# Attention: GpSimd's subtractions for the output weights, split into pieces of 256 columns

## The chip, the cores and the metric

The kernel runs on one core of a Trainium2 chip. The metric is the device time of one execution in microseconds (us), and of several runs the median counts. TensorE is PE (its weight loads are PEld), VectorE is DVE, ScalarE is ACT, GpSimd is POOL, and SyncE, which starts most DMAs, is SP.

## The reference

The reference sends 256 latent tokens of 1024 channels, with 256 context tokens beside them, through four layers. Each layer has a token mixer (attention, Hyena, S5, FNet, in this order) and a SwiGLU channel mixer. Here only the end of the attention layer matters: 8 heads, blocks of 128 queries, a softmax over the keys, and a product of the heads' outputs with `w_o` (1024x1024).

```python
s = jnp.concatenate([s_ctx, s_lat], axis=-1).astype(jnp.float32) * scale
p = jax.nn.softmax(s, axis=-1).astype(vl.dtype)
return jnp.einsum('bhqk,bkhd->bqhd', p[..., :C], vc) + jnp.einsum('bhqk,bkhd->bqhd', p[..., C:], vl)
...
o_lat = jnp.moveaxis(o, 0, 1).reshape(B, L, H * MLA_V) @ w_o
```

## The kernel before, in words

Every engine has a program of its own, put together stage by stage, and semaphores join them. The large matrix products are made of three: a matrix is split into a part in a rounded format (`hi`) and what is left over (`lo`), and the method `product` (lines 951 to 955) adds `hi*hi`, `hi*lo` and `lo*hi`. The class `Split` splits the weights. A panel of 256 output columns lies in one of two ring slots as 8 blocks of 256 columns, 2048 columns on 128 partitions. It is split in two halves of 1024 columns: `round` (line 910, ACT) copies a half to `hi`, and `remain` (line 915) waits for that and subtracts, `lo = w - hi`. Both have their result in SBUF, and `remain` has two inputs there. In most places DVE makes this subtraction. For the first two of the four panels of `w_o` it is GpSimd, in `Mla.gpsimd` (lines 1227 to 1236): two panels by two halves, so four calls of `remain`.

The order of the work around them is written out by hand, in the attention's loop over 32 units (8 heads, and for each head two latent query blocks over 512 keys and two context query blocks over 256 keys). For each unit:

- PE makes the scores three units ahead (`scores`, lines 1322 to 1328), turns the probabilities by four or two transposes (`weigh`, line 1337), and multiplies them with the values one unit behind (`values`, line 1348). Its order is `weigh(u)`, `scores(u+3)`, `values(u-1)`, and then in every second unit a piece of the modulation's matrix product (line 397), whose weights SP loads into `mod_ring`.
- ACT makes the exponentials and their sums (line 1453), copies out the head output of two units earlier (line 1447), and in the units 8, 12, 16 and 20 (`WO_AT`) it rounds one half of a `w_o` panel (line 910).
- DVE makes the reciprocal of the sums (line 1520) and scales the probabilities in SBUF, 512 or 256 columns (line 1522). Then come a small subtraction (line 1514), the maximum of the scores two units ahead (lines 1505 and 1507) and the copy of the turned probabilities out of PSUM (line 1529).
- GpSimd does nothing but the four subtractions. Each waits for its rounding; the next comes four units later.

The semaphore `w_split_ready` counts the halves that are split. For the four halves in question it releases the later matrix product with `w_o`, SP's load of the next panel into the ring slot (line 213), and DVE's own subtractions for the last two panels.

Of the kernel before, what the change touches and what calls it, by code (L numbers as in the profile page):

```python
# [16 lines left out]
F32 = mybir.dt.float32  # L17
F32R = mybir.dt.float32r
ACT = mybir.ActivationFunctionType
ALU = mybir.AluOpType  # L20
# [35 lines left out]
SPLIT = 2  # L56
# [43 lines left out]
def build(nc, A, out, layers=(0, 1, 2, 3)):  # L100
    ctx = ExitStack()
    with ctx:
# [3 lines left out]
        def sem(name):  # L106
            return ctx.enter_context(nc.semaphore(name))
# [121 lines left out]
        class Setup:  # L229
# [36 lines left out]
            def gpsimd(self, pool):  # L266
                nc.gpsimd.memset(silu_c[:, :, :], 0.0).then_inc(silu_zeroed, 1)
                nc.gpsimd.memset(ones[:, :], 1.0).then_inc(consts_set, 1)
                nc.gpsimd.memset(ident[:, :], 0.0).then_inc(consts_set, 1)
                nc.gpsimd.memset(eps, EPS).then_inc(consts_set, 1)  # L270
                nc.gpsimd.memset(sel[:, :, :], 0.0).then_inc(consts_set, 1)
                pool.wait_ge(consts_set, 4)
                nc.gpsimd.affine_select(out=ident[:, :], in_=ident[:, :], compare_op=ALU.not_equal, fill=1.0, base=0,
                                        pattern=[[-1, P]], channel_multiplier=1).then_inc(consts_set, 1)
                nc.gpsimd.affine_select(out=sel[:, :, :], in_=sel[:, :, :], compare_op=ALU.not_equal, fill=1.0, base=0,
                                        pattern=[[-32, 4], [0, P]], channel_multiplier=1).then_inc(consts_set, 1)
# [593 lines left out]
        w_rounded, w_split_ready, w_stepped = sem("w_rounded"), sem("w_split_ready"), sem("w_stepped")  # L870
        n_split, n_stepped = [0], [0]

        class Split:
# [35 lines left out]
                a, b = self.halves(i)[j]  # L909
                nc.scalar.activation(self.hi[:, i % SPLIT, a:b], self.w.slot(i)[:, a:b], ACT.Copy).then_inc(w_rounded, 1)  # L910

            def remain(self, dve, i, j, unit=nc.vector):
                a, b = self.halves(i)[j]
                dve.wait_ge(w_rounded, 2 * (self.s0 + i) + j + 1)
                unit.tensor_tensor(self.lo[:, i % SPLIT, a:b], self.w.slot(i)[:, a:b], self.hi[:, i % SPLIT, a:b].bitcast(F32),  # L915
                                        ALU.subtract).then_inc(w_split_ready, 1)

            def ahead(self, step, eng, i=None):

# [203 lines left out]
        class Mla:  # L1123
# [104 lines left out]
            def gpsimd(self, pool):  # L1228

                pool.wait_ge(x_ready, KD)  # L1230
                pool.wait_ge(mod_used, MOD_EARLY)
                pool.dma_start(self.tab[0:ROPE], A["k_rope"]).then_inc(self.loaded, 16)
                pool.dma_start(self.turn[0:ROPE], A["k_turn"]).then_inc(self.loaded, 16)
                for i in range(2):
                    for half in range(2):
                        self.wo[0].remain(pool, i, half, nc.gpsimd)

            def tensor(self, pe):
                lead_in(pe, self.win, self.pre, [(0, 0, bank[0][:, :]), (0, 1, bank[1][:, :]), (1, 0, bank[2][0:ROPE, :])], self.z_summed)
# [1542 lines left out]
```

## Time and profile before

| | |
|---|---|
| median of 3 runs | 2250.16 us (2249.39 to 2253.13) |
| the profiled execution's own time | 2252.99 us |
| its span in the profile | 2251.2 us |
| mean granted TensorE clock | 0.958 of full speed |
| busy: PE, DVE, ACT, POOL | 94%, 52%, 38%, 7% of the span |
| chain that ended last: PE, DVE, DMA, ACT, POOL | 86%, 7%, 3%, 2%, 0% |

The span is what the profile shows of one execution; 1.8 us of the execution's time lie around it. Times within the trace count from the span's start. The chain that ended last is followed back from the last instruction, at each step to what released it. In brackets behind a row of the timeline stands how long the engine had been idle, and what ended that.

### The profile page before, as it was taken

The numbers are of one execution on the slowest core, as the hardware profiler recorded it, in microseconds if no ns is written. First come the engines' busy times: TensorE is split into PE (matmuls) and PEld (weight loads), VectorE is DVE, ScalarE is ACT, GpSimd is POOL, SyncE is SP. The second block draws the span as 40 slices with busy tenths as digits, with TensorE's granted clock in tenths as the row PEclk, the third lists the DMA queues.
The fourth block names the chain that finished last, engine by engine and source line by source line (L and its number), as shares of the span: only waits on it lengthen the run. The fifth ranks groups of instructions, "written<-read, shape, count | busy, mean of one in ns | idle before, by whom it ended". The sixth has DMA issues, their size and how long they took to land.

```text
span 2251.2 us, 31615 instructions
## 1 busy us (share of the span) xinstructions
PE 2106.3 (94%) x13233; PEld 1650.2 (73%) x13233; DVE 1167.2 (52%) x1961; ACT 865.4 (38%) x1416; POOL 156.0 (7%) x213
## 2 busy tenths in 40 slices
PE   4999999999999989988999999997959899898998
PEld 2756557777777767754558888884948899778997
DVE  2322652655566566636254665765571645526454
ACT  2442224533333453220243334245632544525444
POOL 0000000102001100010001200111110000000000
PEclk8999999999999999999999999998579999999998
DMA  6334341645435546442143433444584555314553
GB/s 255 131 124 168 131 149 38 197 146 169 175 133 190 174 150 226 165 144 75 38 150 120 129 117 115 136 138 159 206 337 138 181 187 187 125 57 150 188 180 102
DMA packets 227243, 342.14 MB, mean 152 GB/s; under 512 B 9590, under 2 KB 190625, under 8 KB 224860
## 3 DMA queue, kind: packets, MB, share of 16 engines
q1 hardware_dynamic: 216064, 310.27, 40.2%
q0 software_dynamic: 10320, 29.58, 4.5%
q8 instruction: 105, 1.72, 0.3%
q10 hardware_dynamic: 716, 0.26, 0.0%
q14 instruction: 38, 0.31, 0.0%
HBM read 317.66 MB, written 24.51 MB: 152 GB/s over the span
## 4 chain that ended last, share of the span: by engine, by line
PE 86%; DVE 7%; DMA 3%; ACT 2%; issue 1%; SPq 0%; POOL 0%; ACTq 0%; DVEq 0%
PE bank L953 20%; PE bank L954 20%; PE bank L955 20%; PE bank L819 4%; PE bank L397 4%; PE bank L864 2%; PE bank L2470 2%; PE bank L1719 1%; DMA mod_ring<-mod_w 1%; PE bank L1348 1%; PE bank L637 1%; DMA arena<-mod_w 1%; PE bank L2052 1%; PE bank L627 1%; PE bank L495 1%; PE bank L1673 1%
## 5 line engine op out<-in xcount | busy, mean ns | idle before, releaser
L953 PE MATMUL bank<-h_hi,w_hi 128*128 128x512 f32 (+1 forms) x1480 | 512.4, 346 | 11.1 <-DVE h_lo L725 10.6
L954 PE MATMUL bank<-h_lo,w_hi 128*128 128x512 f32 (+1 forms) x1480 | 505.0, 341 | 0.0
L955 PE MATMUL bank<-h_hi,w_lo 128*128 128x512 f32 (+1 forms) x1480 | 505.0, 341 | 0.0
L915 DVE TENSOR_TENSOR w_lo<-ring,w_hi 128x1024 fp32r<-128x1024 f32 (+1 forms) x282 | 323.8, 1185 | 285.0 <-ACT w_hi L910 284.9
L953 PEld LDWEIGHTS bank<-h_hi,w_hi 128*128 128x128 f32 x1480 | 283.6, 192 | 49.5 <-DVE h_lo L725 13.3
L910 ACT ACTIVATE w_hi<-ring 128x1024 fp32r<-128x1024 f32 (+1 forms) x282 | 274.0, 1019 | 103.8 <-PE bank L955 100.8
L955 PEld LDWEIGHTS bank<-h_hi,w_lo 128*128 128x128 f32 x1480 | 283.4, 191 | 32.1 <-issue 0.2
L954 PEld LDWEIGHTS bank<-h_lo,w_hi 128*128 128x128 f32 x1480 | 283.8, 192 | 29.3 <-issue 0.2
L953 PE MATMUL bank<-g_hi,w_hi 128*128 128x512 f32 (+1 forms) x704 | 241.1, 342 | 0.0
L954 PE MATMUL bank<-g_lo,w_hi 128*128 128x512 f32 (+1 forms) x704 | 236.9, 337 | 0.0
L955 PE MATMUL bank<-g_hi,w_lo 128*128 128x512 f32 (+1 forms) x704 | 236.7, 336 | 0.0
L953 PEld LDWEIGHTS bank<-g_hi,w_hi 128*128 128x128 f32 x704 | 133.5, 190 | 22.6 <-issue 8.7
L955 PEld LDWEIGHTS bank<-g_hi,w_lo 128*128 128x128 f32 x704 | 133.5, 190 | 14.3
L954 PEld LDWEIGHTS bank<-g_lo,w_hi 128*128 128x128 f32 x704 | 133.6, 190 | 12.9
L1073 ACT ACTIVATE g_hi<-arena 128x512 fp32r<-128x512 f32 (+1 forms) x88 | 45.9, 525 | 234.6 <-DVE arena L1098 234.6
L397 PE MATMUL bank<-mod_ring,silu_c 128*32 128x256 f32 x1408 | 98.6, 406 | 24.6 <-DMA mod_ring<-mod_w 24.6
L1067 ACT ACTIVATE arena<-bank 128x512 f32<-128x512 f32 (+1 forms) x88 | 42.7, 490 | 189.4 <-PE bank L955 187.8
L1098 DVE TENSOR_TENSOR arena<-arena,bank 128x512 f32<-128x512 f32 (+1 forms) x88 | 48.2, 551 | 112.6 <-PE bank L955 110.6
L397 PEld LDWEIGHTS bank<-mod_ring,silu_c 128*32 128x32 f32 x1408 | 40.4, 114 | 66.5 <-DMA mod_ring<-mod_w 31.1
L953 PE MATMUL bank<-h_hi,hy_w_hi 128*128 128x512 f32 x192 | 76.5, 398 | 0.7 <-DVE h_lo L725 0.7
L954 PE MATMUL bank<-h_lo,hy_w_hi 128*128 128x512 f32 x192 | 74.9, 390 | 0.0
L955 PE MATMUL bank<-h_hi,hy_w_lo 128*128 128x512 f32 x192 | 74.8, 390 | 0.0
(328 smaller groups left out, 2978.3 us busy)
## 6 DMA issues: line engine op xcount, KB each, us to landing
ring<-ffn_w SPq DMA_DIRECT2D x120, 1024.0 KB, 5.1
mod_ring<-mod_w SPq DMA_DIRECT2D x88, 1024.0 KB, 6.8
ring<-ffn_w SPq DMA_DIRECT2D x16, 768.0 KB, 4.6
ring<-hy_w_in SPq DMA_DIRECT2D x12, 1024.0 KB, 5.2
arena<-mod_w SPq DMA_DIRECT2D x8, 1024.0 KB, 17.1
s_in_weights<-arena POOLq DMA_DIRECT2D x32, 256.0 KB, 3.2
s_out_weights<-arena POOLq DMA_DIRECT2D x16, 512.0 KB, 3.6
arena<-s_in_weights SPq DMA_DIRECT2D x8, 1024.0 KB, 10.8
```

Source lines behind the costliest of these rows:

```text
L397: last = nc.tensor.matmul(MODB[32 * g:32 * g + 32, 0:256], silu_c[:, k, :], self.slot(m)[:, kk, 256 * g:256 * g + 256], start=(k == 0), st ...
L819: last = nc.tensor.matmul(self.banks[c % 4][:, 0:self.n], v[:, kl, q * P:(q + 1) * P], self.rhs(k), start=(k == 0), stop=(k == self.kk - 1))
L864: last = nc.tensor.matmul(self.bank(c, t)[:, 0:self.n], v[:, k, q * P:(q + 1) * P], self.rhs(k), start=(k == 0), stop=(k == KD - 1))
L910: nc.scalar.activation(self.hi[:, i % SPLIT, a:b], self.w.slot(i)[:, a:b], ACT.Copy).then_inc(w_rounded, 1)
L915: unit.tensor_tensor(self.lo[:, i % SPLIT, a:b], self.w.slot(i)[:, a:b], self.hi[:, i % SPLIT, a:b].bitcast(F32), ALU.subtract).then_inc(w ...
L953: nc.tensor.matmul(o, w[0], v[0], start=first, stop=False)
L954: nc.tensor.matmul(o, w[0], v[1], start=False, stop=False)
L955: return nc.tensor.matmul(o, w[1], v[0], start=False, stop=last)
L1067: nc.scalar.activation(self.silus[:, q, 0:n], self.out(i, q)[:, 0:n], ACT.Silu).then_inc(ffn_silu, 1)
L1073: nc.scalar.activation(g_hi[:, c + q, 0:n], self.silus[:, q, 0:n], ACT.Copy).then_inc(ffn_g_rounded, 1)
L1098: nc.vector.tensor_tensor(self.silus[:, q, 0:n], self.silus[:, q, 0:n], self.out(i, q)[:, 0:n], ALU.mult).then_inc(ffn_product, 1)
L2470: last = nc.tensor.matmul(bank[self.INJECT[n % 2]][:, o:o + 2 * CH], self.et[:, c % 4, 4 * (n % 2) + gb, i, :], self.u[:, 4 * n + gb, :], ...
```

## The change

`remain` takes a number of pieces. It waits once, as before, then issues the subtraction for each piece of the half's columns, and only the last piece counts up `w_split_ready`. `Mla.gpsimd` asks for 4 pieces, so each of its calls issues four instructions of 128x256 in place of one of 128x1024. All other callers keep one piece.

```diff
-            def remain(self, dve, i, j, unit=nc.vector):
+            def remain(self, eng, i, j, unit=nc.vector, pieces=1):
                 a, b = self.halves(i)[j]
-                dve.wait_ge(w_rounded, 2 * (self.s0 + i) + j + 1)
-                unit.tensor_tensor(self.lo[:, i % SPLIT, a:b], self.w.slot(i)[:, a:b], self.hi[:, i % SPLIT, a:b].bitcast(F32),
-                                        ALU.subtract).then_inc(w_split_ready, 1)
+                eng.wait_ge(w_rounded, 2 * (self.s0 + i) + j + 1)
+                w = (b - a) // pieces
+                for c in range(a, b, w):
+                    last = unit.tensor_tensor(self.lo[:, i % SPLIT, c:c + w], self.w.slot(i)[:, c:c + w], self.hi[:, i % SPLIT, c:c + w].bitcast(F32),
+                                              ALU.subtract)
+                last.then_inc(w_split_ready, 1)
...
-                        self.wo[0].remain(pool, i, half, nc.gpsimd)
+                        self.wo[0].remain(pool, i, half, nc.gpsimd, 4)
```

## Rows read from the trace of the kernel before

**Rows 1.** The page: busy time, share of the span, instructions.

```profile
PE 2106.3 (94%) x13233; PEld 1650.2 (73%) x13233; DVE 1167.2 (52%) x1961; ACT 865.4 (38%) x1416; POOL 156.0 (7%) x213
```

**Rows 2.** DVE groups by form, 220 to 340 us: busy us, mean ns.

```profile
L1522 DVE TENSOR_SCALAR arena<-arena,small 128x512 f32<-128x512 f32 x16 | 12.6, 785 | 0.6
...
L1522 DVE TENSOR_SCALAR arena<-arena,small 128x256 f32<-128x256 f32 x16 | 5.7, 353 | 0.6
```

**Rows 3.** The chain of waits, 200 to 350 us: start, length, what.

```profile
259.19 1.83 DVE arena L1522
261.06 0.66 PE bank L1337 x4
...
266.10 0.86 PE bank L1322 x2
...
290.17 0.66 PE bank L1337 x4
...
298.40 0.86 PE bank L1322 x2
```

**Rows 4.** The timeline around the first subtraction: start us, us, engine, line.

```profile
258.37 2.35 POOL L915 TENSOR_TENSOR mla_o_lo<-ring,mla_o_hi 128x1024 fp32r<-128x1024 f32 x1 [215.75 <-ACT mla_o_hi L910]
...
259.02 0.38 PE L374 MATMUL bank<-ident,mod_rows 128*128 128x128 f32 x2
259.19 1.82 DVE L1522 TENSOR_SCALAR arena<-arena,small 128x512 f32<-128x512 f32 x1
...
261.06 0.66 PE L1337 MATMUL bank<-ident,arena 128*128 128x128 f32 x4 [1.66 <-DVE arena L1522]
```

**Rows 5.** The timeline around the second subtraction.

```profile
272.36 2.35 POOL L915 TENSOR_TENSOR mla_o_lo<-ring,mla_o_hi 128x1024 fp32r<-128x1024 f32 x1 [11.63 <-ACT mla_o_hi L910]
...
273.44 1.55 DVE L1522 TENSOR_SCALAR arena<-arena,small 128x512 f32<-128x512 f32 x1
273.60 0.71 PE L1348 MATMUL bank<-arena 128*128 128x128 f32 x4
...
275.05 0.66 PE L1337 MATMUL bank<-ident,arena 128*128 128x128 f32 x4 [0.73 <-DVE arena L1522]
```

**Rows 6.** The timeline around the third and the fourth subtraction.

```profile
287.48 2.35 POOL L915 TENSOR_TENSOR mla_o_lo<-ring,mla_o_hi 128x1024 fp32r<-128x1024 f32 x1 [12.77 <-ACT mla_o_hi L910]
...
288.30 1.81 DVE L1522 TENSOR_SCALAR arena<-arena,small 128x512 f32<-128x512 f32 x1
...
304.66 2.35 POOL L915 TENSOR_TENSOR mla_o_lo<-ring,mla_o_hi 128x1024 fp32r<-128x1024 f32 x1 [14.84 <-ACT mla_o_hi L910]
...
305.75 1.55 DVE L1522 TENSOR_SCALAR arena<-arena,small 128x512 f32<-128x512 f32 x1
```

**Rows 7.** The timeline later in the same loop, with GpSimd idle.

```profile
319.73 0.49 DVE L1522 TENSOR_SCALAR arena<-arena,small 128x512 f32<-128x512 f32 x1
```

**Rows 8.** GpSimd's groups by line, whole span: busy us, mean ns of one.

```profile
L915 POOL TENSOR_TENSOR mla_o_lo<-ring,mla_o_hi 128x1024 fp32r<-128x1024 f32 x4 | 9.4, 2350 | 255.0 <-ACT mla_o_hi L910 255.0
...
L2427 POOL TENSOR_TENSOR ring<-ring 128x896 f32<-128x896 f32 x2 | 4.2, 2078 | 0.2
```

**Rows 9.** The timeline of two GpSimd instructions that follow one another.

```profile
1630.10 2.08 POOL L2427 TENSOR_TENSOR ring<-ring 128x896 f32<-128x896 f32 x1
1632.26 2.09 POOL L2428 TENSOR_TENSOR arena<-arena,ring 128x896 f32<-128x896 f32 x1
```

**Rows 10.** SP's own waits, 200 to 345 us: total, times, longest.

```profile
SPq L360 <- PE bank L397: 107.3, 14, 18.0
```

**Rows 11.** SP's loads of the next two panels (timeline, 318 us).

```profile
318.78 1.09 SPq L213 DMA_DIRECT2D ring<-mla_w_o  x2
```

**Rows 12.** Stretches: busy time (instructions) by engine, granted clock, DMA share, GB/s.

```profile
288.00:292.00 4.00, 2.35 (x11) 0.96 (x9) 3.76 (x9) 0.80 (x4) 1.83 (x1) 0.86 0.60 233
292.00:296.00 4.00, 4.00 (x13) 2.85 (x12) 0.09 (x1) 0.00 (x0) 0.00 (x0) 0.50 0.00 0
...
396.00:400.00 4.00, 2.23 (x24) 1.39 (x24) 3.88 (x7) 1.46 (x4) 0.00 (x0) 1.00 0.99 397
```

## Prediction, made before the changed kernel ran

> **What bounds the kernel now.** I read the page first: PE is busy for 94% of the span and GpSimd for 7% [rows 1]. So GpSimd is no bound by itself, and the question is whether its four subtractions hold up somebody on PE's path. The groups of DVE by form answer that. DVE's scaling of the probabilities (L1522) takes 353 ns at 256 columns but 785 ns at 512, more than twice as much [rows 2]; an undisturbed one of 512 columns takes 0.49 us [rows 7]. The mean hides a split: 12 of the 16 take 0.49 us, and the busy sum of 12.6 us leaves 12.6 - 12 x 0.49 = 6.7 us for the other four, which the timeline shows at 1.82, 1.55, 1.81 and 1.55 us [rows 4 to 6]. Each of these four runs while GpSimd subtracts, and ends 0.28 to 0.29 us after GpSimd does: the first subtraction ends at 258.37 + 2.35 = 260.72, the scaling at 259.19 + 1.82 = 261.01 [rows 4]. An undisturbed scaling needs 0.49 us, so it runs freely for some 0.20 us, is held until GpSimd's instruction is over, and finishes in 0.29 us. The chain of waits, read last, has the stretched scaling as one step of 1.83 us between two steps of PE [rows 3]. So the stalls are on the path, and PE's idle times price them: 1.66 us before L1337 behind the first, 0.73 us behind the second [rows 4, 5].
>
> **The change, part by part.** *The wait and the count.* Each of the four calls still waits once for its rounding, and the count still goes up once, after the last piece. Nothing is queued on GpSimd behind the four calls in this loop, so a later end delays only those who wait for the count: SP's load of the next panels and the last products. SP comes to that load at 318.78 [rows 11]; GpSimd is done at 304.66 + 2.35 = 307.01 [rows 6]. The 11.8 us between them cover any lengthening here. If that cover were gone, each microsecond of a later end would delay the load by as much.
>
> *Sixteen instructions for four.* No row shows 128x256 on GpSimd. Two rows of contiguous subtractions give a slope: (2350 - 2078) / (1024 - 896) = 2.1 ns a column, and 2350 - 1024 x 2.125 = 174 ns fixed [rows 8]. My estimate is 174 + 256 x 2.125 = 718 ns a piece. From below it is a quarter of 2.35, 0.59 us; from above I double the fixed part, 0.90 us. Between two instructions in a row GpSimd leaves 1632.26 - 1630.10 - 2.08 = 0.08 us [rows 9], with a wait between them there; without one I take 0 to 0.08. The set of four takes 2.9 to 3.1 us in place of 2.35, hidden as said.
>
> *The hold on DVE.* The scaling asks 0.20 us after its start: 259.39 in the first case, 1.02 us after GpSimd began, and 273.64, 1.28 us after, in the second. The third and the fourth repeat these (0.82 and 1.09 us from GpSimd's start to L1522's, against 0.82 and 1.08) [rows 4 to 6]. With pieces I expect it to get through when the piece then running ends. The second piece ends 1.44 to 1.52 us after GpSimd began. The hold falls from 1.33 to 0.42-0.50 us in the first and the third case, 0.87 us less. In the second and the fourth it falls from 1.07 to 0.16-0.24 us. That would free 0.87, but PE is busy there with the values (L1348, 273.60) and idled for only 0.73 us [rows 5], so 0.73 counts. The sum is 2 x 0.87 + 2 x 0.73 = 3.20 us. With the cheapest piece (boundaries at 1.18 and 1.77) it is 2 x 1.17 + 2 x 0.58 = 3.5; with the dearest (1.80) 2 x 0.55 + 2 x 0.55 = 2.2; with no hold left 2 x 1.33 + 2 x 0.73 = 4.1 us.
>
> Here one assumption carries the sum: that DVE gets in between two pieces although both are already queued. All rows show one GpSimd instruction at a time against DVE, so no row settles it. I take it as true because the held scaling resumes as soon as the instruction ends, 0.29 us before its own end every time.
>
> The Trainium skill's page SBUF — State Buffer, section Who interferes with whom, has a rule that can be turned against this: the two engines share a pair of ports, "Whoever issues first gets the shared pair for the whole instruction", and issue order decides who blocks. If issuing means being queued, all four pieces are ahead of the scaling, and the gain becomes the loss of the second case below; if it means starting, the sum stands. The rows agree with the hold for a whole instruction (1.82 against 0.49 us) and do not tell the two readings apart.
>
> *What is late next.* The scaling of the next unit, of 256 columns (353 ns on average, so none is held now [rows 2]), may meet the last piece, which ends later than the one instruction did while the scaling comes earlier. It could be held for one piece, 0.9 us at most; I cost this at nothing, since PE has 5.04 us of work from this L1337 to the scores two units later [rows 3], and at 0.9 us a set if that cover were gone. What PE needs from outside follows PE itself: SP's 14 waits here before a load into `mod_ring` are for PE's own reading, 107.3 us in all [rows 10]. So those loads move with PE, and I let the whole 3.20 us stand to the end.
>
> *The sum.* The profiled execution took 2252.99 us, 1.8 beyond its span of 2251.2, and 2.83 us above the median. It has a stretch that may explain this: after the third stall PE's granted clock fell to 0.50 (1.2 of 2.4 GHz) between 288 and 300 [rows 12]. From L1337 behind the first stall to the scores two units later took 266.10 - 261.06 = 5.04 us, behind the third 298.40 - 290.17 = 8.23 [rows 3], so the fall cost 3.19 us. Without it the execution would have taken 2249.80, between the lower two of the three runs. I therefore take the median run as one without this fall: 2250.16 - 3.20 = 2247.0 us. Against the profiled execution's own time the sum gives 2252.99 - 3.20 = 2249.8.
>
> **The rivals.** *A, the forecast:* 2247.0 us, or -0.14%.
>
> *B, the port is not handed over between pieces.* DVE waits for all four, each hold grows by 2.87 - 2.35 = 0.52 to 0.76 us, and PE's idle time with it: four times, 2.1 to 3.0 us more, about 2252.7. For it: the pieces have no wait between them and may follow without a gap. Against it: the prompt resumption above. By the Trainium skill's page SBUF — State Buffer, section Who interferes with whom, this is the case in which queued counts as issued.
>
> *B2, slower:* as B, and the longer stall behind the first or third subtraction makes PE's clock fall where the median run has none. PE's idle time there grows from 1.66 to over 2.2 us; one fall costs 3.19 us: 2250.16 + 2.6 + 3.19 = 2255.9. It decides from one such fall on: B's 2.6 us alone stays within 0.2%, with it the sum goes beyond. Against it: between 396 and 400 PE was busy for only 2.23 of 4 us and kept its full clock [rows 12].
>
> *C, the fall was in the median run too and goes with the stall.* For it: in the profiled execution it came right behind a stall of 1.65 us, which shrinks to 0.8. Against it: the first stall, as long, brought none, and the arithmetic above. Time: 2250.16 - 3.20 - 3.19 = 2243.8.
>
> *D, the change does less than it says, or the time is given back.* Its words speak of three subtractions; the code has four calls and the trace four instructions [rows 8], all of which get pieces, so nothing is left out. A later wait that doesn't move with PE could take the time back: 2250.2. Rows 10 speak against it.
>
> **How the numbers follow.** Chances: A 0.57, B 0.12, B2 0.05, C 0.17, D 0.09. The time is A's, 2247.0. The range takes in C with the cheapest piece, 2250.16 - 3.5 - 3.19 = 2243.5, and at the other end D and the dearest piece in a median run that has the fall, 2252.99 - 2.2 = 2250.8; it leaves out B and B2, 0.17. A measurement of this kernel can tell about 0.2% from no change, 4.5 us. Faster by more than that, below 2245.7, needs C, or 0.08 of A in which the hold vanishes and the run varies by half a microsecond more: 0.25. Slower by more, above 2254.7, is B2: 0.05. The rest, 0.70, is within.
>
> **What would show it.** The changed profile should have 16 GpSimd subtractions of 0.59 to 0.90 us (0.72 by my estimate) in sets of four over some 3 us; four scalings of 0.6 to 1.0 us in place of 1.55 to 1.82, each ending about 0.29 us behind the second piece and not the fourth; PE idle for about 0.8 us behind the first and third set, and for about none behind the second and fourth. Four scalings that grow to 2.1 us or more mean B. Right scalings with an unchanged end mean D. If the stretch behind the third set has its full clock, C's part is separated by the clock's row. The prediction is wrong if the scalings behave as said and the median falls by less than 2 us or by more than 4.

## The result, and the profile after

The changed kernel takes 2244.26 us (median of 8 runs, 2242.01 to 2245.12) against 2250.0 for the kernel before (8 runs). The medians differ by 5.74 us; the ratio of the runs on record is 0.9967, with a 95% interval of 0.9958 to 0.9977. So it is faster by some 0.3%, where the prediction's forecast lay within the 0.2% (4.5 us) that it took for no change; the time is inside its range, near the lower end. The profiled execution took 2244.69 us, its span is 2242.9.

DVE's groups by form, in the changed kernel between 220 and 340 us (busy us, mean ns of one; L1522 is now L1525):

```profile
L1525 DVE TENSOR_SCALAR arena<-arena,small 128x512 f32<-128x512 f32 x16 | 8.8, 550 | 0.6
...
L1525 DVE TENSOR_SCALAR arena<-arena,small 128x256 f32<-128x256 f32 x16 | 5.6, 353 | 0.6
```

The mean of the wide scaling fell from 785 ns [rows 2] to 550; the narrow one stays at 353, so nothing new is held. GpSimd's pieces, from the changed kernel's view of line 917 (min/median/max in ns, first and last start):

```profile
L917 POOL TENSOR_TENSOR mla_o_lo<-ring,mla_o_hi x16: 718/728/911, 258.8 to 301.3; 128x256 fp32r<-128x256 f32 x16
```

And its timeline around the first and the second set of pieces (start us, us):

```profile
258.81 2.97 POOL L917 TENSOR_TENSOR mla_o_lo<-ring,mla_o_hi 128x256 fp32r<-128x256 f32 x4 [216.97 <-ACT mla_o_hi L910]
...
259.46 0.38 PE L374 MATMUL bank<-ident,mod_rows 128*128 128x128 f32 x2
259.63 0.88 DVE L1525 TENSOR_SCALAR arena<-arena,small 128x512 f32<-128x512 f32 x1
...
260.57 0.66 PE L1340 MATMUL bank<-ident,arena 128*128 128x128 f32 x4 [0.73 <-DVE arena L1525]
...
271.86 2.97 POOL L917 TENSOR_TENSOR mla_o_lo<-ring,mla_o_hi 128x256 fp32r<-128x256 f32 x4 [10.08 <-ACT mla_o_hi L910]
...
272.94 0.61 DVE L1525 TENSOR_SCALAR arena<-arena,small 128x512 f32<-128x512 f32 x1
273.10 0.71 PE L1351 MATMUL bank<-arena 128*128 128x128 f32 x4
...
273.65 0.62 PE L1340 MATMUL bank<-ident,arena 128*128 128x128 f32 x4
```

Set these beside [rows 4, 5]: the scaling went from 1.82 to 0.88 us and from 1.55 to 0.61, PE's idle time from 1.66 to 0.73 and from 0.73 to none that the row shows. Two short stretches of the same timeline split the first set:

```profile
258.81 1.42 POOL L917 TENSOR_TENSOR mla_o_lo<-ring,mla_o_hi 128x256 fp32r<-128x256 f32 x2 [216.97 <-ACT mla_o_hi L910]
...
260.19 0.90 POOL L917 TENSOR_TENSOR mla_o_lo<-ring,mla_o_hi 128x256 fp32r<-128x256 f32 x1
```

The first two pieces end at 258.81 + 1.42 = 260.23, the scaling at 259.63 + 0.88 = 260.51, 0.28 us later: the same distance as behind the whole instruction before. The third piece shows 0.90 us in place of 0.72. So DVE got in between two queued pieces, and it was the third piece's turn to be held.

The stalls explain only part of the gain. I measure the attention loop from the first scores to the last matmul with the values. The view by line gives both ends as first and last start, for the changed kernel:

```profile
L1325 PE MATMUL bank<-arena x32: 592/594/697, 224.3 to 318.2; 128*128 128x512 f32 x32
```
```profile
L1351 PE MATMUL bank<-arena x192: 275/275/377, 237.4 to 332.2; 128*128 128x128 f32 x192
```

That is 332.2 - 224.3 = 107.9 us. The same two lines in the profiled execution of the kernel before:

```profile
L1322 PE MATMUL bank<-arena x32: 592/595/1061, 223.9 to 324.7; 128*128 128x512 f32 x32
```
```profile
L1348 PE MATMUL bank<-arena x192: 275/275/581, 237.0 to 338.7; 128*128 128x128 f32 x192
```

There it was 338.7 - 223.9 = 114.8, of which 3.2 were the fall of PE's clock [rows 12]. The changed kernel has no fall there (the view of stretches as in [rows 12]; the third number from the right is the granted clock, 1.00):

```profile
288.00:292.00 4.00, 4.00 (x30) 2.53 (x32) 1.81 (x7) 0.51 (x2) 1.00 (x2) 1.00 0.24 95
292.00:296.00 4.00, 4.00 (x31) 2.47 (x20) 1.67 (x6) 0.36 (x3) 0.00 (x0) 1.00 0.55 171
```

It has one at 392 that the profiled execution before lacked, in the join of the residual, where DVE is busy for nearly all of the time:

```profile
392.00:396.00 4.00, 3.46 (x32) 1.07 (x32) 3.92 (x7) 3.43 (x6) 0.00 (x0) 0.50 0.62 204
```

It costs 0.4 us: a later matmul that starts 163.3 us behind the loop's last one in the trace before starts 163.7 us behind it here. So two questions were open: whether the hold works as thought, and whether the usual run of the kernel before has the fall in its loop.

### The profile page after: what moved, and what is told of

Read it like the earlier page. It is cut to its first block, busy times and chain, and to the rows that moved or that the text cites. A ratio compares the mean times of both kernels' runs of the same rounds, so it can differ in the third digit from the quotient of the medians.

```text
span 2242.9 us, 31627 instructions
## 1 busy us (share of the span) xinstructions
PE 2102.9 (94%) x13233; PEld 1648.8 (74%) x13233; DVE 1164.0 (52%) x1961; ACT 865.2 (39%) x1416; POOL 158.9 (7%) x225
## 4 chain that ended last, share of the span: by engine, by line
PE 88%; DVE 6%; DMA 3%; ACT 2%; issue 1%; SPq 0%; ACTq 0%; DVEq 0%
PE bank L956 21%; PE bank L957 20%; PE bank L958 20%; PE bank L819 4%; PE bank L397 4%; PE bank L864 2%; PE bank L2473 2%; DMA mod_ring<-mod_w 2%; PE bank L1722 1%; PE bank L1351 1%; PE bank L637 1%; DMA arena<-mod_w 1%; PE bank L2055 1%; PE bank L627 1%; PE bank L1676 1%; PE bank L1933 1%
```

## The experiments

All ran on the chip beside the kernel before. Diffs are against the changed kernel unless said otherwise. Loop times run from the first scores to the last values, as above, worked out from each trace.

**Is it the hold? Whole subtractions, behind the scaling (e1, e10).**

```diff
-                        self.wo[0].remain(pool, i, half, nc.gpsimd, 4)
+                        pool.wait_ge(self.probs, self.WO_AT[2 * i + half] + 2)
+                        self.wo[0].remain(pool, i, half, nc.gpsimd)
```

> Here the four subtractions stay whole (128x1024, one instruction each), but each waits until DVE has scaled the probabilities of the unit after its rounding, so that the scaling meets a free GpSimd. Hold theory (what matters is that the scaling of 512 columns waits for a GpSimd instruction, however the subtraction is cut): all 16 scalings of 512 columns take 0.49 us, PE's idle time before L1337 of 1.66 and 0.73 us falls to 0.3 and 0, the stalls are worth 4.1 us, and if the fall of PE's clock behind the third stall goes too, 4.1 + 3.2 = 7.3 us: 2242.7 us. Rival (the gain has to do with short instructions on GpSimd, not with the hold): with whole instructions it stays at 2249 to 2250 us.

> Whole subtractions that begin behind the scaling, once more, against the changed kernel: the loop at 107.1 us against 107.9. Hold theory: 0.8 us faster than the changed kernel, less than the scatter of its runs lets one see. Rival (splitting has a worth of its own): slower than the changed kernel by 1 us or more.

Measured: 2243.58 us (ratio 0.9967, 0.9955 to 0.998) and 2242.93 (0.9972, 0.9961 to 0.9982). The loop took 107.1 us in both traces. The timeline of e1 around the first subtraction:

```profile
259.92 0.38 PE L374 MATMUL bank<-ident,mod_rows 128*128 128x128 f32 x2
260.09 0.49 DVE L1526 TENSOR_SCALAR arena<-arena,small 128x512 f32<-128x512 f32 x1
260.63 0.66 PE L1341 MATMUL bank<-ident,arena 128*128 128x128 f32 x4 [0.33 <-DVE arena L1526]
260.66 2.35 POOL L917 TENSOR_TENSOR mla_o_lo<-ring,mla_o_hi 128x1024 fp32r<-128x1024 f32 x1 [217.46 <-DVE arena L1526]
```

GpSimd's instruction is as long as before, the scaling takes 0.49 us, and PE idles for 0.33 us. So the loop's gain comes from the scaling being free, not from short instructions. The expectation's size was off: 2243.6 and 2242.9 against 2242.7, well within the runs' scatter. The narrow scaling, which now meets the subtraction, grew from 353 to 391 ns on average; that is off PE's path. In these runs the version is the fastest, by 0.8 us in the loop against the changed kernel; the totals scatter too much to show so little.

**Where are the boundaries? Two and eight pieces (e2, e9).** The last argument of `remain` is 2 or 8 in place of 4.

> Two pieces of 512 columns. Boundary theory (the scaling gets in at the end of the piece then running): the boundary lies at 174 + 512 x 2.125 = 1.26 us, with a gap 1.3. Scalings of the first and the third case ask 1.02 us after the start: held for 0.24 to 0.28 us, 0.73 to 0.77 us long. Those of the second and fourth ask at 1.28 us, on the edge: 0.5 us if they come just before the boundary, 1.8 us if the second piece has just begun. Gain against the kernel before from the stalls 2 x 1.05 + 2 x 0.73 = 3.6 us in the one case, 2 x 1.05 - 2 x 0.25 = 1.6 in the other. Rival (the hold simply shrinks with the length of a piece): scalings of 0.49 + half of the old hold, 1.15 and 1.0 us, less gain than with four pieces in every case.

> Eight pieces of 128 columns for each of the four subtractions. The changed kernel's pieces of 256 took 0.74 us from start to start; with 0.54 us of that for the columns, a piece of 128 should take 0.45 to 0.47 us, the set 3.6 to 3.8 us. Boundary theory: the scaling of the first and third set asks 1.02 us after the start and gets in at the third boundary, 1.35 to 1.41 us, or, if a piece is just over 0.50, at the second: scalings of 0.82 to 0.88 us; those of the second and fourth set ask at 1.28 and get in at the same boundary: 0.56 to 0.62 us. So no better than four pieces: loop 107.7 to 107.9 us. Rival (finer is better, hold in proportion to the piece): scalings of 0.49 + 0.2 us, loop 107.3 us or less.

Measured: 2244.43 us (0.9974, 0.9966 to 0.9983) with two and 2244.0 (0.9979, 0.997 to 0.9988) with eight. The timelines of e2 around its first and second set:

```profile
258.13 2.67 POOL L917 TENSOR_TENSOR mla_o_lo<-ring,mla_o_hi 128x512 fp32r<-128x512 f32 x2 [215.69 <-ACT mla_o_hi L910]
...
258.95 0.73 DVE L1525 TENSOR_SCALAR arena<-arena,small 128x512 f32<-128x512 f32 x1
```
```profile
271.03 2.70 POOL L917 TENSOR_TENSOR mla_o_lo<-ring,mla_o_hi 128x512 fp32r<-128x512 f32 x2 [10.22 <-ACT mla_o_hi L910]
...
272.11 0.49 DVE L1525 TENSOR_SCALAR arena<-arena,small 128x512 f32<-128x512 f32 x1
```

and of e9:

```profile
258.08 3.52 POOL L917 TENSOR_TENSOR mla_o_lo<-ring,mla_o_hi 128x128 fp32r<-128x128 f32 x8 [215.67 <-ACT mla_o_hi L910]
...
258.90 0.75 DVE L1525 TENSOR_SCALAR arena<-arena,small 128x512 f32<-128x512 f32 x1
```
```profile
270.99 3.54 POOL L917 TENSOR_TENSOR mla_o_lo<-ring,mla_o_hi 128x128 fp32r<-128x128 f32 x8 [9.39 <-ACT mla_o_hi L910]
...
272.08 0.49 DVE L1525 TENSOR_SCALAR arena<-arena,small 128x512 f32<-128x512 f32 x1
```

Two pieces hold the scaling for less (0.73 us) than four do (0.88): their one boundary, 1.26 us after the start, lies just behind the moment at which the scaling asks, 1.02 us after it, and in the second set just before 1.28. Proportion to the piece's length is ruled out. For eight pieces I expected the next boundary at 1.35 to 1.41 us, and scalings of 0.82 to 0.88; it came at about 1.02 + 0.75 - 0.49 = 1.28 us. A piece took 0.45 us, as expected, but the first four start at 258.08, 258.50, 258.91 and 259.32, 0.41 us apart and not 0.45: by the trace each begins shortly before the one ahead has ended. Both loops took 107.6 us, 0.3 less than with four pieces. So what counts is where a boundary falls against the scaling's request, and 256 columns happen to place it less well than 512 or 128.

**Which stall carries the fall? One subtraction alone (e3, e16) and its complement (e4, e11, e12).**

```diff
-                        self.wo[0].remain(pool, i, half, nc.gpsimd, 4)
+                        self.wo[0].remain(pool, i, half, nc.gpsimd, 4 if (i, half) == (1, 0) else 1)
```

The complement exchanges 4 and 1.

> Four pieces for the third subtraction alone (second panel, first half); the others stay whole. Theory with the clock (behind the third stall PE's clock falls in the usual run of the kernel before, and goes with the stall): the stall is worth 0.9 us and the fall 3.2, so 4.1 us or 2245.9. Rival (the usual run has no such fall): 0.9 us or 2249.1, and the trace's falls elsewhere unchanged.

> Four pieces for the third subtraction alone, a second trace: 110.7 us in the loop without a fall, 113.9 with one behind the first stall, which is still 1.65 us.

> The complement: four pieces for the first, second and fourth subtraction, the third stays whole. Theory with the clock: 0.9 + 0.73 + 0.73 = 2.4 us less than before and the fall behind the third stall still there: 2247.6, which is 3.3 above the changed kernel. Rival (no such fall in the usual run): 0.9 us above the changed kernel, 2245.2. Third way (the fall depends on where the stall lies in time and not on its length): fall gone although the third stall keeps 1.65 us.

> First, second and fourth subtraction in four pieces, the third whole, for a second trace. Without a fall of the clock the loop takes 108.8 us, with one 112. If long stalls bring falls (four falls behind the eight stalls of 1.65 us in four traces of the kernel before), one of this trace and the next should have one behind the third stall; if a first long stall has to go before it, neither has.

> The same kernel for a third trace: 108.8 us in the loop without a fall, 112 with one behind the third stall.

Measured: 2247.77 us for the third alone (0.9988, 0.9979 to 0.9996), between the two times expected, with a loop of 110.7 us and no fall in it in both traces. The complement took 2245.92 (0.998, 0.997 to 0.999), with loops of 108.8 us in all three traces, and no fall in any, although the third stall was there at its full length of 1.65 us. The stalls add up: 111.6 - 110.7 = 0.9 and 111.6 - 108.8 = 2.8 make the 3.7 of the changed kernel. But the expectation that the third stall carries the fall by itself did not come out, and neither did the one that falls follow long stalls one time in two.

**Is the fall usual? The kernel before three times more (e5 to e7), the changed kernel once (e8).** No edit.

> The kernel before once more, as a control and for another trace. Its ratio to itself should be 1.000 within 0.001. Theory of the falls (the usual run of the kernel before loses PE's clock once in the attention loop, and the profiled execution was a usual one): the loop, from the first scores to the last values, again takes some 114.8 us, with 6.8 us at half clock in it. Rival (that fall was this one execution's, and falls move about from run to run): 111.6 us and none in the loop, with falls elsewhere that the first trace did not have.

> The kernel before, for a third trace; same question: 114.8 us in the attention loop with a fall of the clock, or 111.6 us without.

> The kernel before, for a fourth trace; same question. If two or more of the four traces have the fall in the loop, it is usual there and its going explains some 2 us of the gain; if only the first has it, the 2 us beyond the stalls need another source.

> The changed kernel once more. The attention loop should again take 107.9 us, 3.8 us less than the loop before without a fall (111.6), in every theory. Theory of the falls: no fall in the loop and a median 5 to 7 us below the kernel before. Rival (the part of the gain beyond the stalls was chance): a median 3 to 4.5 us below.

Measured: the control's ratio to itself was 1.0002 (0.9993 to 1.0011). The changed kernel's second ratio was 0.9976 (0.9967 to 0.9986), its median 6.5 us below that of the kernel before in the same set of runs (2244.73 against 2251.27), as the theory of the falls said. The loop of the kernel before took 111.6 us in e5, without a fall, and 114.9 and 114.8 in e6 and e7, with falls. The same stretch in e5 and in e7:

```profile
292.00:296.00 4.00, 4.00 (x33) 2.52 (x32) 1.84 (x8) 0.73 (x3) 0.00 (x0) 1.00 0.00 0
```
```profile
292.00:296.00 4.00, 4.00 (x13) 2.91 (x12) 0.00 (x0) 0.00 (x0) 0.00 (x0) 0.50 0.00 0
```

So three of four traces of the kernel before have the fall. The executions traced with it took 2252.99, 2254.43 and 2252.51 us, the one without 2247.02: none lies near the median. In e6 it came in two halves, behind the first and behind the third stall (stretches of e6):

```profile
260.00:264.00 4.00, 2.64 (x7) 1.14 (x8) 3.36 (x9) 0.25 (x2) 1.02 (x1) 0.72 0.39 159
264.00:268.00 4.00, 4.00 (x31) 2.75 (x32) 0.96 (x3) 0.73 (x3) 0.00 (x0) 0.86 0.00 0
288.00:292.00 4.00, 2.45 (x14) 1.55 (x14) 2.71 (x5) 2.73 (x7) 2.35 (x1) 1.00 0.71 234
292.00:296.00 4.00, 3.90 (x10) 2.12 (x10) 1.92 (x8) 0.00 (x0) 0.00 (x0) 0.57 0.07 28
```

The changed kernel's loop took 107.9 us again, without a fall; in the join it has one again, which costs 0.6 us. All traces of changed versions have one there, but for the three with the third subtraction whole; of the kernel before only e6 has, late and short (0.1 us).

**Do the two long stalls bring it? The second and fourth subtraction in pieces (e13 to e15).**

```diff
-                        self.wo[0].remain(pool, i, half, nc.gpsimd, 4)
+                        self.wo[0].remain(pool, i, half, nc.gpsimd, 4 if half == 1 else 1)
```

> Four pieces for the second and fourth subtraction; the first and third stay whole and keep PE idle for 1.65 us each. The loop without a fall: 111.6 less 2 x 0.9 = 109.8 us. If the two long stalls bring the falls, two of the three traces e13 to e15 show 6.8 us at half clock in the loop and 113.0 us, and the median is 1.8 us below the kernel before. If not, no falls and a median 3.5 to 4 us below.

> The same kernel, a second trace: 113.0 us in the loop with a fall, 109.8 without.

> The same kernel, a third trace: 113.0 us in the loop with a fall, 109.8 without.

Measured: 2245.93 us (0.9989, 0.9979 to 0.9999), from 2243.55 to 2253.41. The median is 4.2 us below that of the kernel before in the same set (2250.11), near the expectation without falls; the ratio says 2.5 us, as four of the 12 runs took 2249.6 us or more. The loop took 109.8, 109.8 and 111.4 us; the third trace has half a fall, behind the first stall:

```profile
261.17 0.79 PE L1340 MATMUL bank<-ident,arena 128*128 128x128 f32 x4 [1.66 <-DVE arena L1525]
261.76 1.91 PE L1325 MATMUL bank<-arena 128*128 128x512 f32 x2
```

Two matmuls that take 1.02 us at full clock take 1.91 here. So a long stall can bring a fall with the short ones gone, in one trace of three, between the two and the none that were expected.

| kernel | traces | loop, us | falls in the loop | median, us |
|---|---|---|---|---|
| before | 4 | 114.8, 111.6, 114.9, 114.8 | in 3 | 2250.0 |
| changed | 2 | 107.9, 107.9 | none | 2244.3, 2244.7 |
| whole, behind the scaling | 2 | 107.1, 107.1 | none | 2243.6, 2242.9 |
| two pieces, eight pieces | 2 | 107.6, 107.6 | none | 2244.4, 2244.0 |
| third alone in pieces | 2 | 110.7, 110.7 | none | 2247.8 |
| third alone whole | 3 | 108.8, 108.8, 108.8 | none | 2245.9 |
| second and fourth in pieces | 3 | 109.8, 109.8, 111.4 | in 1 | 2245.9 |

Each changed version's median lies below that of the kernel before in the same set of runs (2250.0, 2251.3, 2249.1 or 2250.1) by 1.1 to 2.8 us more than its loop lies below 111.6. The falls of the kernel before, averaged over its four traces, cost (3.2 + 0 + 3.3 + 3.2) / 4 = 2.4 us. The sizes agree: for the changed kernel 3.7 + 2.4, less some 0.5 in the join, is 5.6 against 5.74. That is no proof, as four traces give the share of falls only roughly, and what lies outside the loop differs by up to 7 us between these traces.

## Why the prediction was right or wrong

- *What bounds, and the hold.* Right. The four wide scalings waited for GpSimd's whole instruction, and freeing them (e1) freed PE.
- *The price of a piece.* Right: 718 to 733 ns for the twelve that were not held, against an estimate of 718. Off the path, as said. The set's 2.97 us against 2.9 to 3.1 is in part luck: the pieces start 0.03 to 0.04 us before the one ahead has ended, where I took a gap of 0 to 0.08, and the held piece's 0.18 us made up for it.
- *The hand-over between queued pieces,* on which the sum rested. Right; B and B2 are out. By the Trainium skill's page SBUF — State Buffer, section Who interferes with whom, the engine that issues first has the shared pair for the whole instruction. The runs bear that out with issuing read as starting: the scaling ended 0.28 us behind the second of four pieces that were all queued.
- *The hold with pieces.* Forecast 0.42 to 0.50 and 0.16 to 0.24 us, measured 0.88 - 0.49 = 0.39 and 0.61 - 0.49 = 0.12, a little less, since the second piece ends 1.42 us after the start and not 1.44 to 1.52.
- *The stall's worth.* The mechanism was right, the term too small: 3.20 us forecast, 111.6 - 107.9 = 3.7 measured. The term of 0.73 for the second and fourth was read off PE's idle time. From the start of the values to the start of L1337 the trace before shows 275.05 - 273.60 = 1.45 us [rows 5], the changed one 273.65 - 273.10 = 0.55: 0.90, because L1337 now begins before the matmul ahead of it has ended. The first and third gave 2.04 - 1.11 = 0.93 (from L374's start) in place of 0.87.
- *Nothing takes it back.* Right but for the fall in the join, which gives back 0.4 and 0.6 us in the two traces after and had no term in the sum. From the first to the last matmul, what lies outside the loop took 2114.6 to 2118.9 us in the four traces before and 2115.7 and 2116.2 in the two after, which tells no more.
- *The step that failed: "I therefore take the median run as one without this fall".* It put the fall's going at nothing, and rested on one subtraction: 2252.99 - 3.19 = 2249.80 fitted between two runs. What lies outside the loop scatters by as much, so that fit said nothing. Three of four traces of the kernel before have the fall in the loop, 2.4 us on average over the four, and none of the six traces of versions without a long stall has one in the loop; of the median's 5.74 us the stalls explain 3.7, which leaves 2.0 for it. That the median run loses it is inferred from this and not shown, as no traced execution lies near the median. By its own sign, a median that falls by more than 4 us, the prediction was wrong. This was rival C, whose chance of 0.17 was too low. Its price, 2243.8, is near the measured 2244.26 in part by luck: it has 0.5 us too little for the stalls and 3.19 for the fall, where 2.0 are left. The argument against it, that the first stall of the same trace brought no fall, treated as a rule what happens in some executions only.

What remains open is what decides whether a stall of 1.65 us brings a fall. Five of 19 such stalls in the traces did: four of the eight in the kernel before, and one of the eleven in other versions. None of the shorter stalls in the loop did, in any kernel. Why the third stall alone brought none in three traces isn't settled.

## What to carry to other kernels

When one form of an instruction has a mean that its other rows don't explain, split it: a few instructions stretched to the end of another engine's instruction are a hold, and they can be freed by moving the other instruction behind them as well as by cutting it up, and a cut helps by where its boundaries fall, not by how fine it is. When a profiled execution shows a fall of PE's clock behind a stall, take a second and a third trace before deciding whether the median has it, and give its going a large part of the chance. A stall's worth is the change in the distance between starts on PE, not PE's idle time in the row.

## What the hardware did that I had not expected

PE's clock fell behind stalls of 1.65 us in some executions and not in others of the same program, with the same instructions at the same distances: the loop of the kernel before took 111.6 us in one trace and 114.8 or 114.9 in three. And a GpSimd instruction that is held by DVE shows a longer time of its own, 0.90 in place of 0.72 us, where DVE's part that overlaps it is 0.28 us.
